# The first mixer's rotation moved into its projection, and small products in another order

## The chip, the cores and the metric

One core of one Trainium2 chip runs the whole program. The time is device microseconds of one execution. Five engines work side by side, each through its own list in order, and wait for one another on semaphores: TensorE (PE; its weight loads are shown as PEld), VectorE (DVE), ScalarE (ACT), GpSimd (POOL) and SyncE (SP), which here only issues transfers. TensorE writes to eight PSUM banks of 128 partitions x 512 values, called PB[0] to PB[7].

## The reference

Two transformer blocks over 256 tokens of width 1024, beside 256 context tokens. The change lies in the first block's token mixer and touches one small product of the second block.

```python
gq, gk, gv, gz, gg, rq, rk, rv, rg = split(h @ w_in)       # _project
log_a = log_sigmoid(gz @ gla_gate_w + gla_gate_b) / 16     # decays of the gated linear attention (GLA)
if rope is not None:                                        # tokens only, not the context
    rq = _apply_rope(rq, rope);  rk = _apply_rope(rk, rope) # a*cos + rotated(a)*sin

# GLA, chunks of 64, both directions
scores = einsum('bhik,bhjk,bhijk->bhij', qc, kc, decay)
o = einsum('bhij,bhjv->bhiv', scores, vc) + einsum('bhik,bhkv->bhiv', qc * exp(b), s)
s = exp(b_end) * s + einsum('bhjk,bhjv->bhkv', kc * exp(b_end - b), vc)
# context state of the retention
s_rf = einsum('bthk,bthv->bhkv', rk_ctx * w, rv_ctx)
# retention, then norms, gates and the output projection
out = concat([o_g, o_r]) @ w_out
x = x + mod[2] * out          # then router, 16 experts, second block
```

The GLA has 4 heads of 64 key values and 128 values, the retention 4 heads of 128 and 128.

## The kernel before, in words

Tokens and context pass through the first projection (`proj1_pairs`) in 14 pairs of output tiles, two pairs to each slab of 512 weight columns. A slab is 2 MB, loaded by SyncE into slot 0 or 1 in turn once the slab two before it has been split. ScalarE and VectorE split each half pair of weights into a high part (`w1_high`) and the rest (`w1_low`), two pairs ahead of their use; TensorE multiplies three times per tile and k (`split_product`, L833 is the line of `mm`, which records every product). Pairs 2 and 3 are GLA values, 4 and 5 retention keys, 6 and 7 retention values, 8 and 9 retention queries, 10 to 13 the two gates. Pairs with values are for tokens and context and have 96 products, the others from 8 on have 48. ScalarE empties the banks of feature-major tiles, VectorE those of the values; the tiles use banks 0 to 3 in turn. Banks 4 to 7 are for everything else.

Between the pairs TensorE also multiplies chunks of the two modulation matrices (`ada_step(n)`: `ada_columns`, 128x2 products of the last chunk, then `ada_rows`, eight products of 32 columns x 512). Chunks 13 to 21 stand between the stages of the mixer. After pair 9 TensorE issues ten decay products (sums of `la`) into banks 4 to 7; ScalarE reads them only after the last tile.

After the projection the order of TensorE is written out by hand: chunk 13, decays within chunks, chunks 14 and 15, context states of the GLA (`kw` x `gv`, 64-column halves), chunk updates (`chunk_update`), chunks 16 and 17, GLA scores (`kd` x `qd`, 64x64), chunk 18, then, once VectorE has written `pg` (gla_step 8), `gv` x `pg`, the chunk-state products (`Sg` x `qe`, 64 rows x 128 columns, 64 moving), chunk 19, the context states of the retention (`kwr` x `rv`), four rotation products (`rot1` x two heads of `rq` or `rk`, banks 6 and 7), chunk 20, retention scores and values, head norms, chunk 21 and the output projection.

Each rotation half is one product of TensorE and three operations of VectorE (times sine out of the bank, which counts up rope_out; the half times cosine; their sum). Banks 6 and 7 alternate, so the third and fourth product wait for VectorE's first operation on the first and second. After the last half VectorE signals rk_ready. Then VectorE multiplies the decayed queries `rqd` by `rq`, head by head, and from the third on scores in turn.

ScalarE writes the retention decays (`decays(hh)`), each between evictions of chunks, and VectorE masks them (`retention_decay(hh)`). GpSimd multiplies `kwr` (the context keys with their decays) in four operations at L791, once retention_decay(3) is done. ScalarE copies the chunk-state products out of banks 4 and 5 (L1800), each as soon as its bank is complete, and VectorE adds `gv` x `pg`. SyncE's loads for the experts start when the output projection is done.

In the second block the gated unit multiplies four groups of 64 columns in each layer (`sg_ps`).

Of the kernel before, what the change touches and what calls it, by code (L numbers as in the profile page):

```python
# [21 lines left out]
ALU = mybir.AluOpType  # L22
AX = mybir.AxisListType

P = 128
T = 256
# [6 lines left out]
NC = T // CH  # L33
GH = RH = 4
# [12 lines left out]

PROJ1 = [0, 512, 2080, 2592, 1568, 1056, 3104]
PARTS2 = [0, 8, 2, 4, 6]
# [77 lines left out]
def build(nc, ap, out):  # L127
    with ExitStack() as ctx:
# [365 lines left out]
        def proj1_pairs():  # L494

            s = float(P) ** -0.5

            def fm(dst, m, func=None):
                return (P, T, None, m % 2 * P, "A", dst[:, m, :], func)  # L500

            def tm(dst, p):
                return [(P, 512, 2 * x, 0, "D", dst[:, 2 * x:2 * x + 2, p * 256:(p + 1) * 256], None)
                        for x in range(2)]
            out = [[fm(gq, m, 0.125) for m in range(2)],
                   tm(gktm, 0)]
            out += [tm(gv, 0) + [(P, T, "turned", m, "A", gk[:, m, :], None) for m in range(2)], tm(gv, 1)]
            out += [[(P, 512, 2, 0, "A", rktm[:, 0:2, p * 256:(p + 1) * 256], s)]
                    + [fm(rk, 2 * p + m, s) for m in range(2)] for p in range(2)]
            out += [tm(rv, p) for p in range(2)]  # L510
            for dst, func in ((rq, None), (sgg, "silu"), (srg, "silu")):
                out += [[fm(dst, 2 * p + m, func) for m in range(2)] for p in range(2)]
            return out
# [8 lines left out]

        PAIR_END = [int(x) for x in np.cumsum([len(g) + (n == 2) for n, g in enumerate(proj1_pairs())])]

        class Tiles:
# [253 lines left out]
        def _(pool):  # L779
# [6 lines left out]
            pool.dma_start(resid[:, :, T:N2], ap["ctx2T"]).then_inc(S("second_in"), 16)  # L786
            pool.wait_ge(S("dec_ready"), 4)
            pool.wait_ge(S("log_steps"), 4)
            for x in range(2):
                for d in range(2):  # L790
                    i_ = nc.gpsimd.tensor_tensor(  # L791
                        kwr[:, x, d, :].rearrange("p (a b) -> p a b", a=4), rktm[:, x, :].rearrange("p (a b) -> p a b", a=4),
                        bc(wk[:, x, d * 4:d * 4 + 4], 2, [P, 4, P]), ALU.mult)
            i_.then_inc(S("kwr_ready"), 1)
            pool.wait_ge(S("mix1_ready"), 2)
# [29 lines left out]
        def _(pe):  # L825
# [125 lines left out]
            for c in range(2):  # L951
                used[c] += (4, 3)[c]
            for p, pair in enumerate(proj1_pairs()):
                pe.wait_ge(S("w_lo_ready"), 2 * p + 2 + LEAD)
                for x, (_, N, tt, col, owner, _, _) in enumerate(pair):
# [12 lines left out]
                    for y in range(1 if tt is None else 2):  # L968
                        for k in range(KT):
# [4 lines left out]
                            else:  # L974
                                c_ = slice((tt + y) * P, (tt + y + 1) * P)
                                m = split_product(PB[t % 4][:, y * 256:(y + 1) * 256],
                                                  (hh1[k][:, c_], h_lo[k][:, c_]), w, k == 0, k == KT - 1)
                    m.then_inc(S("tile_in"), 1)
                    if p == 1 and x == 1:
                        ada_step(5)  # L980
# [17 lines left out]
                if p in PROJ1_ADA:  # L998
                    if p == 4:
                        pe.wait_ge(S("gate_out"), 4)  # L1000
                    ada_step(*PROJ1_ADA[p])
                if p == 9:
                    pe.wait_ge(S("ada_part"), ADA_MIX)
                    pe.wait_ge(S("mod_out"), 5)
                    pe.wait_ge(S("c1_in"), 32)
                    pe.wait_ge(S("la_lg_wk"), 1)
                    c0t, c1t = la[:, 2, :], la[:, 3, :]
                    mm(PB[4][:, 0:256], c1("sufC", P), c0t[:, 0:256], True, False)
                    mm(PB[4][:, 0:256], ones, c1t[:, 0:256], False, True)
                    mm(PB[4][:, 256:512], c1("prefC", P), c0t[:, 256:512]).then_inc(S("decay_ps"), 1)  # L1010
                    mm(PB[5][:, 0:256], c1("sufC", P), c1t[:, 0:256])
                    mm(PB[5][:, 256:512], ones, c0t[:, 256:512], True, False)
                    mm(PB[5][:, 256:512], c1("prefC", P), c1t[:, 256:512], False, True).then_inc(S("decay_ps"), 1)
                    for tt in range(2):
                        mm(PB[6 + tt][:, 0:256], c1("sufS", P), la[:, tt, 0:256])
                        mm(PB[6 + tt][:, 256:512], c1("prefS", P), la[:, tt, 256:512]).then_inc(S("decay_ps"), 1)
# [24 lines left out]
            for d in range(2):  # L1041
                for hh in range(GH):
                    for tt in range(2):
                        m = mm(PB[4][(hh % 2) * 64:(hh % 2) * 64 + 64, (d * 2 + hh // 2) * P:(d * 2 + hh // 2 + 1) * P],
                               kw[:, tt, d * 256 + hh * 64:d * 256 + hh * 64 + 64],
                               gv[:, 2 + tt, hh * P:(hh + 1) * P], tt == 0, tt == 1)
            m.then_inc(S("state_ps"), 1)
# [21 lines left out]
            pe.wait_ge(S("gla_step"), 5)  # L1069
            for hp2 in range(2):  # L1070
                for c in range(NC):
                    for hp in range(2):
                        for d in range(2):
                            a = hp2 * 64
                            col = (((c // 2) * 2 + hp) * 2 + d) * 64
                            m = mm(PB[4 + hp2][(c % 2) * 64:(c % 2) * 64 + 64, col:col + 64],
                                   kd[a:a + 64, d, hp * 256 + c * 64:hp * 256 + c * 64 + 64],
                                   qd[a:a + 64, d, hp * 256 + c * 64:hp * 256 + c * 64 + 64])
                m.then_inc(S("gla_ps"), 1)
            ada_step(18)  # L1080
# [6 lines left out]
            m.then_inc(S("gla_ps"), 1)  # L1087
            for hp2 in range(2):
                a = hp2 * 64
                for hp in range(2):  # L1090
                    for c in range(NC):
                        for d in range(2):
                            m = mm(PB[4 + hp2][:, hp * 256 + c * 64:hp * 256 + c * 64 + 64],
                                   Sg[a:a + 64, d, c, hp, :], qe[a:a + 64, d, hp * 256 + c * 64:hp * 256 + c * 64 + 64],
                                   d == 0, d == 1)
                m.then_inc(S("gla_ps"), 1)

# [9 lines left out]
            m.then_inc(S("ret_ps"), 1)  # L1107
            for n, src in enumerate((rq, rk)):
                for half in range(2):
                    b = 6 + half  # L1110
                    if n:
                        pe.wait_ge(S("rope_out"), half + 1)
                    m = mm(PB[b], c1("rot1", P), src[:, 2 * half:2 * half + 2, :])
                    m.then_inc(S("ret_ps"), 1)
            ada_step(20)
# [313 lines left out]
            for layer in range(2):  # L1429
# [126 lines left out]
                for u, (s_, qt, hh) in enumerate(units):  # L1556
# [5 lines left out]
                    if u == 7:  # L1562

                        pe.wait_ge(S("ln_var"), layer + 2)
                        pe.wait_ge(S("svn_ready"), layer + 2)
                        for g in range(4):
                            for x in range(nf // P):
                                c_ = g // 2 * T + x * P
                                m = mm(PB[5][(g % 2) * 64:(g % 2) * 64 + 64, c_:c_ + P],
                                       sv[:, x, g * 64:(g + 1) * 64], sgw[:, layer, g, :])  # L1570
                        m.then_inc(S("sg_ps"), 1)
# [79 lines left out]
        def _(act):  # L1651
# [73 lines left out]
            n = 0  # L1725
            for p, pair in enumerate(proj1_pairs()):
# [7 lines left out]
                if p == 1:  # L1734
                    ada_out(5)
                for M, N, tt, _, owner, dst, func in pair:
                    if owner == "A":
# [369 lines left out]
        def _(dve):  # L2107
# [115 lines left out]
            w1_low(3)  # L2223
            first_apply(4, 1)
            n = 0
            for p, pair in enumerate(proj1_pairs()):
# [16 lines left out]
                if p == 6:  # L2243
                    modulation(12, [(0, 16, 48)], 7)
                if p == 7:
                    dve.wait_ge(S("log_steps"), 2)
# [58 lines left out]

            retention_decay(3)
            dve.wait_ge(S("gla_ps"), 2)
            for hp2 in range(2):
# [15 lines left out]

            for n, src in enumerate((rq, rk)):
                for half in range(2):
                    dve.wait_ge(S("ret_ps"), 2 * n + half + 2)
                    tmp = tmp1[:, 2 * n + half, :].rearrange("p (a b) -> p a b", a=2)
                    tt(tmp, PB[6 + half][:, :].rearrange("p (a b) -> p a b", a=2), bc(c1("sin1", T), 1, [P, 2, T]), ALU.mult) \
                        .then_inc(S("rope_out"), 1)  # L2330
                    sh = src[:, 2 * half:2 * half + 2, :]
                    link(tt(sh, sh, bc(c1("cos1", T), 1, [P, 2, T]), ALU.mult))
                    i_ = tt(sh, sh, tmp, ALU.add)
            i_.then_inc(S("rk_ready"), 1)
            dve.wait_ge(S("rk_ready"), 1)
# [672 lines left out]
```

## Time and profile before

| | |
|---|---|
| timed runs | 1842.21 us median of 3 (1841.85 to 1842.24) |
| the profiled execution, and its span | 1841.61 us, 1839.7 us |
| TensorE busy, mean granted clock | 1686.2 us (92%), 0.965 |
| VectorE, ScalarE, GpSimd busy | 872.7 (47%), 556.3 (30%), 63.6 us (3%) |
| transfers | 526.57 MB, mean 286 GB/s |
| chain that ended last | PE 66%, DMA 26%, DVE 4%, ACT 2% |

Their ends overlap, since they are pipelined, so the distance from start to start is what one costs, and a group's busy time holds the tail of its last one.

### The profile page before, as it was taken

The page shows a single profiled execution, that of the slowest core. Times are in us where ns is not written, and L with a number is a line of the kernel's source. Part 1 is how long each engine was busy: PE and PEld are TensorE (multiplying, and loading weights), DVE is VectorE, ACT ScalarE, POOL GpSimd, SP SyncE. Part 2 cuts the span into 40 slices and gives each one's busy share as a digit, 9 for nine tenths or more (in the row PEclk, how much of TensorE's full clock was granted, in tenths as well). Part 3 has the DMA queues.
Part 4 walks back from the last instruction along what each step waited for, and adds up shares of the span by engine and source line. Part 5 has one row for each costly group of instructions (what it writes and reads, how often), then busy time and mean ns, then how long its engine had stood idle before and what let it go on. Part 6 is the DMA issues. An engine that isn't in the chain of part 4 may idle for free.

```text
span 1839.7 us, 30483 instructions
## 1 busy us (share of the span) xinstructions
PE 1686.2 (92%) x12978; PEld 1279.9 (70%) x12978; DVE 872.7 (47%) x1603; ACT 556.3 (30%) x975; POOL 63.6 (3%) x116
## 2 busy tenths in 40 slices
PE   6999998899989888888989997988999998989997
PEld 3789776455545555555545555958999887679997
DVE  4313633424552211111111226967777886577776
ACT  3234420512310200000000005545444544454443
POOL 0000000100000000000000000000000000000000
PEclk9999988999999999999999998989999989899999
DMA  9844733799999999999999997363454353535430
GB/s 391 366 174 161 313 145 134 293 426 424 425 424 425 424 425 425 424 425 425 425 424 424 425 425 321 115 248 138 163 183 157 137 207 138 206 138 184 183 137 23
DMA packets 60212, 526.57 MB, mean 286 GB/s; under 512 B 6458, under 2 KB 9786, under 8 KB 22208
## 3 DMA queue, kind: packets, MB, share of 16 engines
q1 hardware_dynamic: 45936, 471.18, 63.1%
q0 software_dynamic: 14160, 53.70, 7.2%
q8 instruction: 91, 1.49, 0.3%
q14 instruction: 25, 0.20, 0.0%
HBM read 523.80 MB, written 1.05 MB: 285 GB/s over the span
## 4 chain that ended last, share of the span: by engine, by line
PE 66%; DMA 26%; DVE 4%; ACT 2%; issue 1%; SPq 0%; DVEq 0%; ACTq 0%
PE bank L833 66%; DMA big<-in_w_exp_down 10%; DMA big<-in_w_exp_up 7%; DMA big<-in_w_exp_gate 7%; DVE big L2115 2%; DMA big<-in_w_ada 1%; DMA big<-in_ada_half 1%; DVE big L2153 0%; DVE big L2823 0%; DVE big L2557 0%; ACT w_hi L1957 0%; SPq L654 0%; ACT big L1899 0%; PE bank L1322 0%; ACT big L2021 0%
## 5 line engine op out<-in xcount | busy, mean ns | idle before, releaser
L833 PE MATMUL bank<-big 128*32 128x352 f32 (+11 forms) x7406 | 996.4, 421 | 124.2 <-DMA big<-in_w_exp_down 33.2
L833 PEld LDWEIGHTS bank<-big 128*32 128x32 f32 (+6 forms) x7406 | 600.1, 145 | 503.9 <-issue 282.3
L833 PE MATMUL bank<-h_lo,w_hi 128*128 128x256 f32 x1552 | 445.1, 287 | 0.0
L833 PE MATMUL bank<-h_hi,w_hi 128*128 128x256 f32 x1408 | 403.3, 286 | 18.7 <-DVE h_lo L2146 12.0
L833 PE MATMUL bank<-h_hi,w_lo 128*128 128x256 f32 x1408 | 403.2, 286 | 0.0
L2115 DVE TENSOR_TENSOR w_lo<-big,w_hi 128x1024 fp32r<-128x1024 f32 x212 | 258.0, 1225 | 137.3 <-ACT w_hi L2083 56.2
L833 PEld LDWEIGHTS bank<-h_lo,w_hi 128*128 128x128 f32 x1552 | 301.0, 194 | 0.7
L833 PEld LDWEIGHTS bank<-h_hi,w_hi 128*128 128x128 f32 x1408 | 273.2, 194 | 23.9 <-issue 14.6
L833 PEld LDWEIGHTS bank<-h_hi,w_lo 128*128 128x128 f32 x1408 | 270.8, 192 | 0.7
L2115 DVE TENSOR_TENSOR big<-big 128x256 f32<-128x256 f32 (+6 forms) x217 | 113.5, 529 | 212.4 <-ACT big L1933 146.6
L2083 ACT ACTIVATE w_hi<-big 128x1024 fp32r<-128x1024 f32 x120 | 126.6, 1055 | 96.9 <-PE bank L833 96.9
L2427 DVE SCALAR_TENSOR_TENSOR big<-bank,big 128x256 f32<-128x256 f32 x128 | 53.1, 478 | 134.9 <-PE bank L833 134.9
L2575 DVE SCALAR_TENSOR_TENSOR big<-bank,big 128x256 f32<-128x256 f32 x72 | 31.9, 480 | 137.7 <-PE bank L833 137.7
L2833 DVE SCALAR_TENSOR_TENSOR big<-bank,big 128x256 f32<-128x256 f32 x144 | 68.6, 481 | 24.7 <-PE bank L833 24.5
L1957 ACT ACTIVATE w_hi<-big 128x1024 fp32r<-128x1024 f32 x64 | 67.2, 1054 | 43.1 <-PE bank L833 43.0
L833 PE MATMUL bank<-w_hi,h_lo 128*128 128x256 f32 x272 | 76.8, 282 | 0.0
L1933 ACT ACTIVATE big<-bank 128x256 f32<-128x256 f32 x32 | 12.3, 383 | 189.5 <-PE bank L833 189.5
L1857 ACT ACTIVATE big<-bank 128x256 f32<-128x256 f32 x16 | 6.1, 382 | 177.0 <-PE bank L833 177.0
L833 PE MATMUL bank<-w_hi,hh 128*128 128x256 f32 x192 | 54.4, 284 | 0.0
L833 PE MATMUL bank<-w_lo,hh 128*128 128x256 f32 x192 | 54.0, 281 | 0.0
L2687 DVE SCALAR_TENSOR_TENSOR big<-big 128x256 f32<-128x256 f32 x128 | 53.1, 489 | 0.0
L833 PEld LDWEIGHTS bank<-w_hi,h_lo 128*128 128x128 f32 x272 | 51.4, 189 | 0.5 <-issue 0.5
(252 smaller groups left out, 1111.0 us busy)
## 6 DMA issues: line engine op xcount, KB each, us to landing
big<-in_w_exp_gate SPq DMA_DIRECT2D x64, 1408.0 KB, 21.6
big<-in_w_exp_up SPq DMA_DIRECT2D x64, 1408.0 KB, 21.7
big<-in_w_exp_down SPq DMA_DIRECT2D x48, 1536.0 KB, 22.9
big<-in_mlp_w SPq DMA_DIRECT2D x32, 2048.0 KB, 7.8
big<-in_w_in SPq DMA_DIRECT2D x17, 2048.0 KB, 12.3
big<-in_u_w POOLq DMA_DIRECT2D x64, 512.0 KB, 9.3
big<-in_w_ada SPq DMA_DIRECT2D x12, 2048.0 KB, 14.5
big<-in_ada_w SPq DMA_DIRECT2D x12, 2048.0 KB, 9.2
```

The costliest lines, as they stand in the source:

```text
L833: return nc.tensor.matmul(o, l, r, start=start, stop=stop)
L1857: A(ye, PB[6][:, 0:256], ACT.Copy).then_inc(S("ye_out"), 1)
L1933: A(c_h1[:, r % 2, u_, :], PB[n % 2][:, 0:T], ACT.Relu).then_inc(S("c_relu"), 1)
L1957: A(proj_split(w_hi, j), proj_unit(layer, j) if j < 28 else w_unit(j - 28), ACT.Copy) \
L2083: A(round_split(w_hi, m), w_unit(m), ACT.Copy).then_inc(S("w_hi_ready"), 1)
L2115: return V.tensor_tensor(o, a, b, op)
L2427: i_ = V.scalar_tensor_tensor(resid[:, t, 0:T], PB[5 + t // 2 % 2][:, (t % 2) * T:(t % 2 + 1) * T], modv[:, 0, 40 + t, 0:1], resid[:, t, 0 ...
L2575: return V.scalar_tensor_tensor(c_x[:, dt, :], src, modv[:, 1, row + dt, 1:2], c_x[:, dt, :], ALU.mult, ALU.add)
L2687: i_ = V.scalar_tensor_tensor(acc[:, m, :], win, sc, acc[:, m, :], ALU.mult, ALU.add)
L2833: return V.scalar_tensor_tensor(resid[:, dt, 0:T], bank[:, 0:T], modv[:, 1 + layer, row + dt, 0:1], resid[:, dt, 0:T], ALU.mult, ALU.add)
```

## The change

1. The slab of the retention queries goes ahead of that of the retention values: pairs 6 and 7 are now the queries, 8 and 9 the values.
2. The rotation is done within the projection, keys first: TensorE issues the four products behind pairs 6, 7 and 8 and within pair 9, VectorE does its operations behind its weight splits of pairs 7, 8 and 9 (two halves there), with the not yet used gate tiles as temporary. TensorE and ScalarE then each have one new wait at pair 10.
3. The decay products come after pair 10 instead of 9.
4. `kwr` is multiplied by VectorE, between retention_decay(3) and the mask products, instead of by GpSimd.
5. Products of 64 rows or 64 columns are put in an order in which neighbours use different rows or columns of the array. The GLA scores and the chunk-state products now signal both their banks at their end.

```diff
-PROJ1 = [0, 512, 2080, 2592, 1568, 1056, 3104]
+PROJ1 = [0, 512, 2080, 1568, 2592, 1056, 3104]
...
+            out += [[fm(rq, 2 * p + m) for m in range(2)] for p in range(2)]
             out += [tm(rv, p) for p in range(2)]
-            for dst, func in ((rq, None), (sgg, "silu"), (srg, "silu")):
-                out += [[fm(dst, 2 * p + m, func) for m in range(2)] for p in range(2)]
+            for dst in (sgg, srg):
+                out += [[fm(dst, 2 * p + m, "silu") for m in range(2)] for p in range(2)]
...
+        ROPE1 = [(rk, 0), (rk, 1), (rq, 0), (rq, 1)]
...
-            pool.wait_ge(S("dec_ready"), 4)
-            pool.wait_ge(S("log_steps"), 4)
-            for x in range(2):
-                for d in range(2):
-                    i_ = nc.gpsimd.tensor_tensor(
...
+            def rope_product(n):
+
+                src, half = ROPE1[n]
+                pe.wait_ge(*tiles.emptied(PAIR_END[4 + n] - 1))
+                if n == 0:
+                    pe.wait_ge(S("c1_in"), 32)
+                elif n == 1:
+                    pe.wait_ge(S("mod_out"), 5)
+                else:
+                    pe.wait_ge(S("rope_out"), n - 1)
+                mm(PB[6 + n % 2], c1("rot1", P), src[:, 2 * half:2 * half + 2, :]).then_inc(S("rope_ps"), 1)
...
+                    if p == 9 and x == 0:
+                        rope_product(3)
...
-                if p == 9:
+                if 6 <= p <= 8:
+                    rope_product(p - 6)
+                if p == 10:
+                    pe.wait_ge(S("rope_out"), 4)
                     pe.wait_ge(S("ada_part"), ADA_MIX)
-                    pe.wait_ge(S("mod_out"), 5)
-                    pe.wait_ge(S("c1_in"), 32)
...
             for d in range(2):
-                for hh in range(GH):
+                for hp in range(2):
                     for tt in range(2):
...
+                        for hh in (2 * hp, 2 * hp + 1):
...
-            for hp2 in range(2):
-                for c in range(NC):
-                    for hp in range(2):
-                        for d in range(2):
...
+            for cp in range(NC // 2):
+                for hp in range(2):
+                    for d in range(2):
+                        for c in (2 * cp, 2 * cp + 1):
+                            for hp2 in range(2):
...
+            m.then_inc(S("gla_ps"), 2)
...
-            for hp2 in range(2):
-                a = hp2 * 64
-                for hp in range(2):
-                    for c in range(NC):
-                        for d in range(2):
+            for hp in range(2):
+                for c in range(NC):
+                    for d in range(2):
+                        for hp2 in range(2):
+                            a = hp2 * 64
                             m = mm(PB[4 + hp2][:, hp * 256 + c * 64:hp * 256 + c * 64 + 64],
                                    Sg[a:a + 64, d, c, hp, :], qe[a:a + 64, d, hp * 256 + c * 64:hp * 256 + c * 64 + 64],
                                    d == 0, d == 1)
-                m.then_inc(S("gla_ps"), 1)
+            m.then_inc(S("gla_ps"), 2)
...
-            for n, src in enumerate((rq, rk)):
-                for half in range(2):
-                    b = 6 + half
-                    if n:
-                        pe.wait_ge(S("rope_out"), half + 1)
-                    m = mm(PB[b], c1("rot1", P), src[:, 2 * half:2 * half + 2, :])
-                    m.then_inc(S("ret_ps"), 1)
...
-                        for g in range(4):
+                        for gp in range(2):
                             for x in range(nf // P):
...
+                                for g in (2 * gp, 2 * gp + 1):
...
+                if p == 10:
+                    act.wait_ge(S("rk_ready"), 1)
...
+            def rope(n):
+
+                src, half = ROPE1[n]
+                sh, tmp = src[:, 2 * half:2 * half + 2, :], sgg[:, 2 * (n % 2):2 * (n % 2) + 2, :]
+                dve.wait_ge(S("ada_ps"), ADA_MIX)
+                dve.wait_ge(S("rope_ps"), n + 1)
+                tt(tmp, PB[6 + n % 2][:, :].rearrange("p (a b) -> p a b", a=2), bc(c1("sin1", T), 1, [P, 2, T]), ALU.mult) \
+                    .then_inc(S("rope_out"), 1)
+                link(tt(sh, sh, bc(c1("cos1", T), 1, [P, 2, T]), ALU.mult))
+                i_ = tt(sh, sh, tmp, ALU.add)
+                if n == 3:
+                    i_.then_inc(S("rk_ready"), 1)
...
+                for x in {7: (0,), 8: (1,), 9: (2, 3)}.get(p, ()):
+                    rope(x)
...
             retention_decay(3)
+            dve.wait_ge(S("dec_ready"), 4)
+            dve.wait_ge(S("log_steps"), 4)
+            for x in range(2):
+                for d in range(2):
+                    i_ = tt(kwr[:, x, d, :].rearrange("p (a b) -> p a b", a=4), rktm[:, x, :].rearrange("p (a b) -> p a b", a=4),
+                            bc(wk[:, x, d * 4:d * 4 + 4], 2, [P, 4, P]), ALU.mult)
+            i_.then_inc(S("kwr_ready"), 1)
```

VectorE's twelve rotation operations behind its GLA sums are taken out.

## Rows read from the trace of the kernel before

**Rows 1.** The chain of waits, 0 to 420 us: start, length, what (xcount).

```profile
81.56 116.92 PE bank L833 x940
...
198.94 20.87 PE bank L833 x224
...
228.89 24.23 PE bank L833 x138
...
377.01 20.81 DMA big<-in_w_exp_gate
```

**Rows 2.** Stretches of the mixer, TensorE: stretch, length, busy (records), clock, DMA share, GB/s.

```profile
209.90:214.25 4.35, 4.35 (x84) 1.00 0.96 369
228.89:232.25 3.36, 3.36 (x16) 0.56 1.00 424
232.25:235.20 2.95, 2.95 (x27) 1.00 1.03 433
235.20:242.60 7.40, 7.40 (x40) 0.50 0.08 33
242.60:244.40 1.80, 1.80 (x9) 0.50 0.00 0
244.40:248.00 3.60, 3.60 (x18) 0.50 0.00 0
248.00:252.07 4.07, 4.07 (x36) 0.89 0.77 233
```

**Rows 3.** TensorE by form (array rows*columns, moving), in stretches: busy us, mean ns.

```profile
L833 PE MATMUL bank<-big 128*128 128x128 f32 x32 | 3.8, 278 | 0.0
...
L833 PE MATMUL bank<-big 64*64 64x128 f32 x48 | 2.5, 273 | 0.0
L833 PE MATMUL bank<-big 128*64 128x128 f32 x32 | 2.0, 277 | 0.0
...
L833 PE MATMUL bank<-big 128*128 128x512 f32 x8 | 4.1, 619 | 0.8 <-DVE big L2115 0.8
...
L833 PE MATMUL bank<-big 32*128 32x256 f32 x8 | 1.1, 400 | 0.0
...
L833 PE MATMUL bank<-big 64*128 64x64 f32 x29 | 6.4, 418 | 0.0
```

**Rows 4.** Timeline, the rotation, 252 to 264 us: start, length, what, idle before.

```profile
253.14 0.69 DVE L2115 TENSOR_TENSOR big<-bank,big 128x512 f32<-128x512 f32 x1 [8.43 <-PE bank L833]
253.74 1.41 DVE L2115 TENSOR_TENSOR big<-big 128x512 f32<-128x512 f32 x2
255.07 0.68 DVE L2115 TENSOR_TENSOR big<-bank,big 128x512 f32<-128x512 f32 x1
...
260.98 2.00 PE L833 MATMUL bank<-big 128*128 128x256 f32 x8 [1.41 <-DVE big L2115]
263.61 12.38 PE L833 MATMUL bank<-big 128*128 128x256 f32 x60 [0.63 <-DVE big L2115]
```

**Rows 5.** Timeline and groups by form, VectorE, GpSimd and ScalarE, 221 to 254 us.

```profile
223.72 4.39 POOL L791 TENSOR_TENSOR big<-big 128x512 f32<-128x512 f32 x4 [56.41 <-DVE big L2115]
224.87 1.17 DVE L2115 TENSOR_TENSOR big<-big 64x256 f32<-64x256 f32 x1
...
L2115 DVE TENSOR_TENSOR big<-big 64x256 f32<-64x256 f32 x1 | 0.4, 423 | 0.0
...
252.27 1.08 ACT L1810 ACTIVATE big<-bank 128x512 f32<-128x512 f32 x2 [3.56 <-PE bank L833]
```

**Rows 6.** Timeline, end of a value pair and a light pair, and the decays.

```profile
160.26 0.29 PE L833 MATMUL bank<-hh,w_hi 128*128 128x256 f32 x1
165.90 0.28 PE L833 MATMUL bank<-hh,w_hi 128*128 128x256 f32 x1
161.56 2.36 DVE L2115 TENSOR_TENSOR w_lo<-big,w_hi 128x1024 fp32r<-128x1024 f32 x2 [0.40 <-ACT w_hi L1704]
171.51 4.48 PE L833 MATMUL bank<-big 128*128 128x256 f32 x20
```

More of the change, by code:

```diff
@@ L786, in _ @@
             pool.dma_start(resid[:, :, T:N2], ap["ctx2T"]).then_inc(S("second_in"), 16)
-            pool.wait_ge(S("dec_ready"), 4)
-            pool.wait_ge(S("log_steps"), 4)
-            for x in range(2):
-                for d in range(2):
-                    i_ = nc.gpsimd.tensor_tensor(
-                        kwr[:, x, d, :].rearrange("p (a b) -> p a b", a=4), rktm[:, x, :].rearrange("p (a b) -> p a b", a=4),
-                        bc(wk[:, x, d * 4:d * 4 + 4], 2, [P, 4, P]), ALU.mult)
-            i_.then_inc(S("kwr_ready"), 1)
             pool.wait_ge(S("mix1_ready"), 2)
@@ L1041, in _ @@
             for d in range(2):
-                for hh in range(GH):
+                for hp in range(2):
                     for tt in range(2):
-                        m = mm(PB[4][(hh % 2) * 64:(hh % 2) * 64 + 64, (d * 2 + hh // 2) * P:(d * 2 + hh // 2 + 1) * P],
-                               kw[:, tt, d * 256 + hh * 64:d * 256 + hh * 64 + 64],
-                               gv[:, 2 + tt, hh * P:(hh + 1) * P], tt == 0, tt == 1)
+                        for hh in (2 * hp, 2 * hp + 1):
+                            m = mm(PB[4][(hh % 2) * 64:(hh % 2) * 64 + 64, (d * 2 + hp) * P:(d * 2 + hp + 1) * P],
+                                   kw[:, tt, d * 256 + hh * 64:d * 256 + hh * 64 + 64],
+                                   gv[:, 2 + tt, hh * P:(hh + 1) * P], tt == 0, tt == 1)
             m.then_inc(S("state_ps"), 1)
@@ L1069, in _ @@
             pe.wait_ge(S("gla_step"), 5)
-            for hp2 in range(2):
-                for c in range(NC):
-                    for hp in range(2):
-                        for d in range(2):
-                            a = hp2 * 64
[L1075 to L1078, printed above, removed]
-                m.then_inc(S("gla_ps"), 1)
+            for cp in range(NC // 2):
[4 more added lines that the diff above has]
+                                a = hp2 * 64
+                                col = ((cp * 2 + hp) * 2 + d) * 64
+                                m = mm(PB[4 + hp2][(c % 2) * 64:(c % 2) * 64 + 64, col:col + 64],
+                                       kd[a:a + 64, d, hp * 256 + c * 64:hp * 256 + c * 64 + 64],
+                                       qd[a:a + 64, d, hp * 256 + c * 64:hp * 256 + c * 64 + 64])
+            m.then_inc(S("gla_ps"), 2)
             ada_step(18)
@@ L1087, in _ @@
             m.then_inc(S("gla_ps"), 1)
-            for hp2 in range(2):
-                a = hp2 * 64
-                for hp in range(2):
-                    for c in range(NC):
-                        for d in range(2):
+            for hp in range(2):
+                for c in range(NC):
+                    for d in range(2):
+                        for hp2 in range(2):
+                            a = hp2 * 64
                             m = mm(PB[4 + hp2][:, hp * 256 + c * 64:hp * 256 + c * 64 + 64],
@@ L1095, in _ @@
                                    d == 0, d == 1)
-                m.then_inc(S("gla_ps"), 1)
+            m.then_inc(S("gla_ps"), 2)
             ada_step(19)
@@ L1565, in _ @@
                         pe.wait_ge(S("svn_ready"), layer + 2)
-                        for g in range(4):
+                        for gp in range(2):
                             for x in range(nf // P):
-                                c_ = g // 2 * T + x * P
-                                m = mm(PB[5][(g % 2) * 64:(g % 2) * 64 + 64, c_:c_ + P],
-                                       sv[:, x, g * 64:(g + 1) * 64], sgw[:, layer, g, :])
+                                for g in (2 * gp, 2 * gp + 1):
+                                    c_ = gp * T + x * P
+                                    m = mm(PB[5][(g % 2) * 64:(g % 2) * 64 + 64, c_:c_ + P],
+                                           sv[:, x, g * 64:(g + 1) * 64], sgw[:, layer, g, :])
                         m.then_inc(S("sg_ps"), 1)
@@ L2323, in _ @@
             i_.then_inc(S("gla_step"), 1)
[L2325 to L2334, printed above, removed]
             dve.wait_ge(S("rk_ready"), 1)
```

## The prediction

> **What bounds the kernel now.** I read the chain of waits first [rows 1]. Between 198.94 us, where the first projection ends, and 377 us it runs over TensorE, with short pieces of ScalarE and VectorE; the first transfer in it comes at 377.01 us, in the experts. So what the first mixer gains or loses ahead of its output projection moves the start of the expert weights and the end of the program one for one; no load is late there. The stretches of that mixer, with the granted clock [rows 2], show two things. TensorE ran at 0.50 of its clock (1.2 GHz) from 235.2 to 248 us, though busy all the time, and at 0.56 from 228.89 to 232.25, after 1.8 us of idling. And in the eight microseconds from 252.07 on it is often idle: the rotation goes back and forth between TensorE and VectorE [rows 4]. Third I read the small products by form [rows 3], to see which run beside each other.
>
> **Products between rows 0-63 and 64-127.** One full-array product of 128 columns costs two records of about 112 ns (32 records in 3.6 us from first start to last, busy 3.8 with the tail). The chunk updates, also 128 columns but alternating between two halves of the array's columns, take 2.5 / 48 = 52 ns a record: two at a time [rows 3]. Products on 32 rows and all 128 columns, in row groups that alternate in part, took 1.1 us for 8 records of 256 columns, where 8 x 224 = 1.8 us would be one after the other: row groups overlap too, weight loads included. The chunk-state products (64 rows, 128 columns, 64 moving) are grouped by row half today, so none of them overlaps except at the one change: 27 records in 2.95 us at clock 1.00, 109 ns each, and 213 ns at 0.50 (29 records busy 6.4 us, the last one's tail of 0.42 included) [rows 2, 3]. The edit alternates the halves, bank 4 and bank 5. I expect two at a time: 64 x 109 / 2 = 3.5 us at full clock, 64 x 213 / 2 = 6.8 at half.
> The Trainium skill (TensorE: Matmul & The Clock Gate, Part 3, The mechanism) says that a weight load overlaps matmuls in flight only where the row group differs. [...]
>
> **The clock in that stretch** decides the size. Before, gv x pg (16 records, 3.4 us at 0.56) had just brought the clock back to 1.00 when the chunk-state products, one at a time on half the rows, ran 2.95 us at 1.00 and then lost it; it stayed at 0.50 through the rest of them, ada chunk 19 (1.8 + 3.6 us) and into the kwr products [rows 2]. Chunk updates and context states, which keep half the array going, ran at 1.00 from 209.9 to 214.25. Alternated chunk-state products have that density. I take: gv x pg 3.4 us at half clock as before (TensorE idles longer ahead of it), then full clock. That gives 3.4 + 3.5 + 2.8 (columns and rows of a chunk, half of 1.8 + 3.6 and a little for the seam) + 3.6 (kwr) = 13.3 us from 228.89, where now 252.07 - 228.89 = 23.2: **-9.9**. If the clock stays at half through: 3.4 + 6.8 + 1.8 + 3.6 + 4.1 = 19.7, **-3.5**. I keep both for the range.
>
> **What goes from after the kwr products.** From 252.07 to 260.98 stand the four rotations, chunk 20 and idle time. After the change only chunk 20 (2.8 us) lies between the kwr products and the scores; ScalarE's state copies (1.1 us [rows 5]) fit beside it. 8.9 - 2.8 = **-6.1**. The scaling of the queries (four VectorE operations of 0.6 us) can then run early, in VectorE's idle time, so the 0.63 us that TensorE waits at 262.98 for the first scored head goes nearly: **-0.5** [rows 4].
>
> **What comes into the projection.** The same four products of 128x512: 8 records busy 4.1 us, some 0.93 us each [rows 3]: **+3.7**; TensorE has no idle time there that would hide them [rows 1]. VectorE takes 3 x 0.65 = 1.93 us a half (253.14 to 255.07) and is mostly idle in the projection [rows 4, 6], so halves 0 and 1 cost nothing; products 2 and 3 wait for rope_out of a half whose VectorE work began at least one value tile (5.7 us) earlier, so they don't stall. The last half is the tight one. Its first operation releases the decays behind pair 10. After a value pair VectorE ends its two weight splits at 3.7 us into the next pair (160.26 to 163.92), then rope(2) 1.93 and the first third of rope(3) 0.65: 6.3 us. Pair 10 is a light one of 5.64 us (160.26 to 165.90) [rows 6]: TensorE waits **+0.7** (0 if the splits end earlier; 2 if VectorE is late by more). ScalarE holds pair 10's evictions until rk_ready, 7.7 us into pair 10, then two evictions and two splits end at about 11.9 on VectorE; pair 12 needs them after pair 10, the wait, the decays (20 records from 171.51, 4.4 us) and pair 11: 16.4 us. Covered with 4 us to spare; the decays' later place itself costs nothing, as ScalarE reads them only after the last tile. The order of weight slabs (queries ahead of values) leaves TensorE's sum as it is; the tightest slab then has two light pairs and one heavy (22 us).
>
> **VectorE ahead of gv x pg.** 228.89 is reached from ada chunk 17 by ScalarE's last decays, VectorE's retention decay, the mask products and four additions into pg [rows 5]. GpSimd's four kwr products (4.39 us from 223.72) run beside these: three of the additions take 1.17 us, the last, without them, 0.42. Moved to VectorE they go: -3 x 0.75 = -2.2; but kwr itself stands ahead of the mask products: 4 x 0.61 = +2.4 (two operations of 128x512 in SBUF end 1.41 us after the first's start, starting 0.6 to 0.7 apart [rows 4]). **+0.2**, between -0.5 and +0.6.
>
> **Small orders.** Context states, halves alternated per product rather than every two: 32 records at 63 ns now, 54 if always two at a time: **-0.3**; they stand ahead of chunk 17 and so on the chain. GLA scores: shorter by a microsecond or so, but behind chunk 18 TensorE then waits for VectorE anyway, as it does now before 228.89: **0**. The gated unit of the second block, 8 products in each of two layers, by the same 9 ns: **-0.3**. Both chunk-state banks are now released together, so ScalarE's two copies (0.6 us each, as rows 5's of the states) and VectorE's two sums (0.65 each) start only at the end, about 2.6 us for a chunk 19 of 2.8: just hidden, **0**.
>
> **The clock elsewhere.** Everything lies some 4 us later, and the column products (128x2, 1.9 us, nearly no work for the array) at 214.25 may now cost the clock as those behind the GLA scores seem to today (the clock is down when gv x pg starts). A following chunk's rows take 3.6 instead of 1.9 us at half clock [rows 2], so the price is 1.7; at even chances **+0.8**.
>
> **Sum:** -9.9 - 6.1 - 0.5 + 3.7 + 0.7 + 0.2 - 0.3 - 0.3 + 0.8 = -11.7. The profiled execution took 1841.61 us (span 1839.7, 1.9 around it), so 1829.9; the median of the timed runs lies 0.6 above it: **1830.5 us**.
>
> **Rivals.**
> 1. The clock stays at half through the chunk-state products and chunk 19: the overlap is there, but 6.4 us less come of it: 1830.5 + 6.4 = 1836.9. For it: a longer idle time ahead of gv x pg, and 55% clock today in this place. Against: the clock did rise at the end of gv x pg today.
> 2. Row halves don't overlap at 128 columns of weights; that stage stays at its 23.2 us and the rest gives -1.8: 1840.4, hardly to be told from no change. Against it the 32-row products.
> 3. Slower: the clock falls at the column products of 214.25 and doesn't come back before the retention scores. Chunks 16 and 17 +3.6, kwr +3.1 (7.2 for 4.1), chunk 20 +2.8 beside rival 1: 1836.9 - 0.8 + 9.5 = 1845.6. It decides as soon as kwr and chunk 20 run at half. Against it: rows of ada chunks and full-array products brought the clock back each time (244.4 to 252.07).
>
> **Chances.** Forecast 0.52, rival 1 0.27, rival 2 0.12, rival 3 0.06, others 0.03. The range, 1827 to 1839, has below it the sum without wait and clock price (1829.0) and 2 us for clock falls behind the mixer that may shift, above it rival 1 with a longer wait. A measurement of this kernel tells about 0.2% (3.7 us) from no change. Faster by more 0.80, within it 0.13, slower 0.07.
>
> **What would show it.** Chunk-state products: 64 records in about 3.5 us, granted clock 1.00 in them. The time from the end of the kwr products to the first retention score: 2.8 us. Between pair 10 and the decays 0.7 us of waiting for VectorE. The pg additions 0.42 each, gv x pg starting as far behind chunk 17 as today (9.1 us). The forecast is wrong if the clock reads 0.50 from gv x pg on, or if these 64 records still start 109 ns apart.

## The result

The changed kernel ran in 1838.74 us (median of 18 executions, 1827.65 to 1845.09), the kernel before beside it in 1842.68 (18, 1837.73 to 1849.69). The ratio is 0.9967, with a 95% interval of 0.9953 to 0.998: 6.1 us less (3.7 to 8.7), where 11.7 less was forecast. The two medians lie 3.9 us apart and the two means 4.8, both within that interval; "less" in the text below goes by the ratio. The sign was as forecast, the size about half of it. The profiled execution took 1831.39 us (span 1829.6), 10.2 less than that of before; it was one of the quicker ones.

TensorE in the changed kernel, by stretch (from, to, length; busy and records; granted clock; DMA share; GB/s). They are: projection, chunk 13 to gv x pg, gv x pg, chunk-state products, chunk 19, kwr products, chunk 20, retention scores to the router, router to the first expert.

```profile
36.83:200.48 163.65, 162.74 (x1293) 1.00 0.59 233
200.48:232.36 31.88, 27.29 (x321) 0.94 0.98 392
232.36:235.75 3.39, 3.39 (x17) 0.56 1.02 435
235.75:239.54 3.79, 3.79 (x66) 1.00 0.49 203
239.54:242.30 2.76, 2.76 (x24) 1.00 0.00 0
242.30:246.14 3.84, 3.84 (x39) 1.00 0.74 230
246.14:248.71 2.57, 2.57 (x25) 1.00 1.02 434
248.71:314.95 66.24, 55.87 (x261) 0.91 0.39 151
314.95:343.14 28.19, 25.21 (x126) 0.84 0.59 248
```

Against [rows 2]: the 10.4 us of chunk-state products have become 3.79, with the clock at 1.00 instead of 0.64, and chunk 19 runs in 2.76 instead of 5.3. From the end of the kwr products to the scores there are 2.57 us of busy TensorE, where the rotation stood in [rows 4].

The same stretches of the kernel before, where no row of it stands above:

```profile
37.94:198.94 161.00, 160.53 (x1284) 0.99 0.59 234
198.94:228.89 29.95, 28.16 (x321) 0.93 0.98 393
...
252.24:260.98 8.74, 6.53 (x32) 1.00 0.39 144
260.98:327.86 66.88, 55.88 (x257) 0.92 0.37 146
327.86:354.53 26.67, 23.70 (x126) 0.88 0.61 261
```

The projection took 2.65 us more here (with no time at half clock in it; before had 3.4 us), the way to gv x pg 1.9 more, the last stretch 1.5 more. So the mixer and the router, from chunk 13 to the first expert, took 142.7 us instead of 155.6.

VectorE's and TensorE's timeline of the changed kernel (start, length, what, idle before):

```profile
173.61 2.36 DVE L2123 TENSOR_TENSOR w_lo<-big,w_hi 128x1024 fp32r<-128x1024 f32 x2 [0.40 <-ACT w_hi L1710]
175.89 0.69 DVE L2123 TENSOR_TENSOR big<-bank,big 128x512 f32<-128x512 f32 x1
176.49 1.41 DVE L2123 TENSOR_TENSOR big<-big 128x512 f32<-128x512 f32 x2
177.82 0.68 DVE L2123 TENSOR_TENSOR big<-bank,big 128x512 f32<-128x512 f32 x1
...
178.56 4.58 PE L828 MATMUL bank<-big 128*128 128x256 f32 x20 [0.44 <-DVE big L2123]
...
230.58 1.72 DVE L2123 TENSOR_TENSOR big<-big 64x256 f32<-64x256 f32 x4
232.36 30.74 PE L828 MATMUL bank<-big 128*128 128x128 f32 x228 [4.59 <-DVE big L2123]
```

The sine product of the last rotation half starts at 177.82, and TensorE waits 0.44 us for its end before the decays. The four additions into pg take 1.72 us together, not three times 1.17 and 0.42 [rows 5]. Ahead of gv x pg TensorE idles 4.59 us.

### The profile page after: what moved, and what is told of

Same layout as the page of the kernel before. It is cut to its first block, busy times and chain, and to the rows that moved or that the text cites. A ratio compares the mean times of both kernels' runs of the same rounds, so it can differ in the third digit from the quotient of the medians.

```text
span 1829.6 us, 30492 instructions
## 1 busy us (share of the span) xinstructions
PE 1678.4 (92%) x12978; PEld 1270.8 (69%) x12978; DVE 872.6 (48%) x1607; ACT 555.7 (30%) x975; POOL 59.2 (3%) x112
## 4 chain that ended last, share of the span: by engine, by line
PE 66%; DMA 26%; DVE 4%; ACT 2%; issue 1%; SPq 0%; DVEq 0%; ACTq 0%
PE bank L828 66%; DMA big<-in_w_exp_down 10%; DMA big<-in_w_exp_up 7%; DMA big<-in_w_exp_gate 7%; DMA big<-in_w_ada 1%; DVE big L2123 1%; DMA big<-in_ada_half 1%; DVE big L2161 0%; DVE big L2843 0%; DVE big L2577 0%; DVE w_lo L2123 0%; ACT w_hi L1965 0%; ACT big L1907 0%; PE bank L1327 0%; DVE big L2447 0%
## 5 line engine op out<-in xcount | busy, mean ns | idle before, releaser
L828 PE MATMUL bank<-big 128*128 128x256 f32 (+11 forms) x7406 | 990.8, 421 | 121.9 <-DMA big<-in_w_exp_down 33.4
L828 PEld LDWEIGHTS bank<-big 128*32 128x32 f32 (+6 forms) x7406 | 592.4, 144 | 500.9 <-issue 286.5
L2123 DVE TENSOR_TENSOR big<-big 128x256 f32<-128x256 f32 (+6 forms) x221 | 113.7, 521 | 213.8 <-ACT big L1941 147.1
L2595 DVE SCALAR_TENSOR_TENSOR big<-bank,big 128x256 f32<-128x256 f32 x72 | 31.9, 481 | 137.9 <-PE bank L828 137.9
```

What stands on the lines that cost most here:

```text
L828: return nc.tensor.matmul(o, l, r, start=start, stop=stop)
L2123: return V.tensor_tensor(o, a, b, op)
L2595: return V.scalar_tensor_tensor(c_x[:, dt, :], src, modv[:, 1, row + dt, 1:2], c_x[:, dt, :], ALU.mult, ALU.add)
```

## The experiments

**What was open.** Of one execution each, the profiles come near the forecast (10.2 us less); over many, half of the gain is missing. Theory C: the granted clock differs from execution to execution, in the chunk-state products above all, and the profiles show one draw of it. Rival F: the spread has another cause. Rival G: the order of the products gives its gain back. Later rivals D and E stand with their runs. Twelve runs were made, four at a time beside the kernel before, each four on another chip: eight kernels with an edit, and the two kernels of the change again.

"Time at half clock" below is 2 x (1 - mean granted clock) x span, since the clock has two levels.

**The kernel before, again** (no edit).

> The kernel before, timed against itself, for the spread of its executions and for the granted clock of each. Theory C (the clock decides execution by execution): its times spread over some 8 us as those of the changed kernel do (1827.65 to 1845.09), and follow the time at half clock, 2 x (1 - mean clock) x span, with about 0.41 us each us, which is the slope over the 18 runs of the changed kernel. Rival F (the spread is something else, such as transfers): no such relation, or a slope far from 0.5. Ratio 1.000 within 0.1% for both.

Measured: 1844.51 us median of 12 (1840.99 to 1848.06), the kernel before beside it 1843.54 (35, 1839.27 to 1851.96), ratio 0.9997 (0.9982 to 1.0011). Over the 35 executions the time follows the time at half clock with a correlation of 0.88, but with 0.29 us per us (over the 12, 0.74 and 0.24); over the 18 of the changed kernel it was 0.95 and 0.41. The relation is as C expects and not as F does, but the slope is not the 0.41 that C expected and lies further from 0.5, so this run alone doesn't rule F out. As I read it, the slope depends on where the clock falls, a stretch that waits for others costing less; no run shows that by itself. The three executions on which I had rested the absolute time (1841.85 to 1842.24) were closer together than the kernel's own spread of 12 us, and at its lower side.

**The changed kernel, again** (no edit), and two single executions more.

> The changed kernel again, for a second profile and more executions beside the kernel before on one chip. Theory C: the median lies between 1836 and 1840, at equal time at half clock it is 8 to 9 us faster than the kernel before, and a median difference smaller than that means that it spends some 5 to 10 us more at half clock; the second profile shows a different set of falls than the first (18.9 us less or more in the mixer is possible). Rival F: the second profile shows the same falls within 3.4 us and a longer span for another cause.

> The changed kernel, a third profile: does the clock hold in the chunk-state products (3.8 us, 0 at half) a third time, or does it fall as with the order alone (7.1 us)? Theory C: in one of a few executions it falls, which brings the mean below the forecast's gain. Rival D: 3.8 us again, and the mixer within 0.5 us of 142.8 us from chunk 13 to the first expert.

> The changed kernel, a fourth profile, for the share of executions in which the clock falls in the chunk-state products (2 held, 1 fell so far). Theory C: either 3.8 us with clock 1.00 or 7.1 at 0.50, nothing between; from chunk 13 to the first expert 143 us in the one case and 147 in the other.

Measured: 1836.98 us median of 12, ratio 0.9962 (0.9945 to 0.9979). The mean time at half clock was 137 us in these and 143 in the first 18, 141 in the 35 of before: not more than before has. At an equal 141 us of it, by a line through each set, the changed kernel is 6 to 7 us faster, not the 8 to 9 expected. So that part of the expectation missed. The two single executions took 1834.85 and 1840.73 us. The second profile (x1_after_again), stretches as above from gv x pg to the kwr products:

```profile
236.39:240.00 3.61, 3.61 (x17) 0.53 0.98 418
240.00:243.78 3.78, 3.78 (x66) 1.00 0.55 230
243.78:246.55 2.77, 2.77 (x25) 1.00 0.00 0
246.55:250.39 3.84, 3.84 (x39) 1.00 0.72 222
```

The third (x2_changed_look), from chunk 13 on:

```profile
202.99:233.17 30.18, 25.60 (x320) 0.98 0.98 395
233.17:236.88 3.71, 3.71 (x16) 0.50 1.01 433
236.88:243.98 7.10, 7.10 (x66) 0.50 0.40 168
243.98:249.21 5.23, 5.23 (x24) 0.51 0.00 0
```

The fourth (x3_changed_look), with the projection first and the last stretch behind:

```profile
40.56:205.75 165.19, 164.28 (x1292) 0.99 0.57 222
...
239.65:246.74 7.09, 7.09 (x66) 0.50 0.39 164
...
324.61:352.83 28.22, 25.24 (x127) 0.84 0.58 248
```

The chunk-state products took 3.8 us in two profiles and 7.1 in two, with nothing between, nearly twice as long at half the clock. From chunk 13 to the first expert it is 142.7 and 143.0 us where the clock held, 147.1 in both where it did not, 155.6 and 155.9 in two profiles of before. In the two that held it there, the clock fell for 3.4 us before that, in the rows of chunks 16 and 17, and the way to gv x pg took 31.9 instead of 30.2 us. So the difference between the two cases is 4.2 us, less than the 6.4 of my two sums. C holds.

What parts the two cases stands in the idle time ahead of gv x pg. Its last 1.5 us in the first profile, in that of the order alone (below) and in the third:

```profile
230.86:232.36 1.50, 0.00 (x1) 0.85 0.97 415
```

```profile
235.58:237.08 1.50, 0.00 (x0) 0.69 0.94 404
```

```profile
231.67:233.17 1.50, 0.00 (x0) 0.62 0.97 415
```

By these clocks it fell 0.4 us ahead of gv x pg in the first, and 0.9 and 1.1 us ahead in the other two (1.2 in the fourth). In the second profile, and in the one with kwr on GpSimd below, this stretch reads 1.00, so it fell only when gv x pg had begun. In these three (the first, the second and the one with kwr on GpSimd) it was back at 1.00 by the start of the chunk-state products or 0.2 us into them; in the three others gv x pg ran at 0.50 throughout and did not bring it back. In the three profiles with the old order and no added products (two of before, one of the rotation alone) TensorE idled 1.8 to 2.1 us there instead of 4.3 to 4.6, and the clock came back every time.

**The rotation alone.** Everything of items 1 to 3 of the change, the rest as before.

```diff
+                if 6 <= p <= 8:
+                    rope_product(p - 6)
...
+                for x in {7: (0,), 8: (1,), 9: (2, 3)}.get(p, ()):
+                    rope(x)
```

> Only the rotation moved (slab order, products and waits in the projection, decays a pair later); the products' order and GpSimd's kwr as before. By the terms of the sum: +3.7 + 0.7 - 6.1 - 0.5 = -2.2 us, so 1840.4. Theory C adds the clock on either side, since the small products still lose it: -5 to +1. Rival G (the change's gain lies in the rotation, the order of products gives back through the clock): -5 or more.

Measured: 1840.64 us, ratio 0.9978 (0.9964 to 0.9992), 4.1 us less than before (1.5 to 6.6). The 2.2 of my terms lie within, G's 5 as well. The profile has the step in two rows (chunk-state products, chunk 20):

```profile
241.18:251.56 10.38, 10.38 (x66) 0.65 0.33 140
...
261.16:263.73 2.57, 2.57 (x24) 1.00 0.94 402
```

The first is as before, the second is the stretch of 8.74 us cut to 2.57.

**The order alone.**

```diff
-            for hp2 in range(2):
-                a = hp2 * 64
-                for hp in range(2):
+            for hp in range(2):
                 for c in range(NC):
                     for d in range(2):
+                        for hp2 in range(2):
+                            a = hp2 * 64
```

(and the GLA scores, the context states and the gated unit, as in the change)

> Only the order of the small products changed. By the terms: -9.9 where the clock is held, -3.5 where it stays at half, -0.6 for the context states and the gated unit: -10.5 or -4.1. Theory C: the mean over executions lies between these, -4 to -8. Rival G: 0 to -2, because the shorter busy time makes the clock fall more often elsewhere.

Measured: 1837.88 us, ratio 0.9958 (0.994 to 0.9975), 7.7 us less (4.6 to 11.1): within C's -4 to -8; G, which expected 0 to -2, falls. Its profile is a draw in which the clock had gone (gv x pg, chunk-state products, chunk 19):

```profile
237.08:240.79 3.71, 3.71 (x16) 0.50 1.03 442
240.79:247.89 7.10, 7.10 (x66) 0.50 0.39 162
247.89:253.18 5.29, 5.29 (x24) 0.50 0.00 0
```

The two parts alone give 4.1 and 7.7 us, together 6.1 or 7.0. Their intervals are 2 to 3 us wide on either side, so that this is not shown to be more than the draws.

**kwr left on GpSimd** (rotation and order only).

> The changed kernel with kwr left on GpSimd (rotation and order only). By my term the move costs 0.2 us: equal within 0.6. If the move explains why rotation alone (-4.2 in the mean) and order alone (-5.9) do not add up to the whole (-6.8), this kernel is 2 to 3 us faster than the changed one. The additions into pg then take 1.17 again and gv x pg starts within 0.3 us of the changed kernel's place behind chunk 17.

Measured: 1836.71 us, ratio 0.9972 (0.9956 to 0.9987), where the changed kernel has 0.9967 and 0.9962. The move of kwr doesn't explain the missing gain, and no effect of it can be told from the times. In its profile the way from chunk 13 to gv x pg takes 31.59 us instead of 31.88. Its profile shows the chunk-state products at 3.89 us with clock 0.97, and the last stretch as short as before:

```profile
239.14:243.03 3.89, 3.89 (x66) 0.97 0.62 261
...
318.46:345.07 26.61, 23.68 (x127) 0.88 0.62 263
```

**Unread products in the idle time ahead of gv x pg.** If the clock decides, keeping TensorE at work there must help although it adds work.

```diff
             ada_step(18)
+            pe.wait_ge(S("rk_ready"), 1)
+            for _ in range(4):
+                mm(PB[6], c1("rot1", P), rk[:, 0:2, :])
```

> The changed kernel with four products that nobody reads (128x512, rot1 x rk, into bank 6) behind chunk 18, where TensorE idled 4.6 us ahead of gv x pg. Theory C (the clock decides): the clock is at 1.00 in gv x pg (1.9 us instead of 3.4) and always in the chunk-state products, so 1.5 us less than the changed kernel where that one held the clock, about 5 less where it did not: mean 1 to 4 us below the changed kernel (about 1834 to 1836.5, where before is 1844). Rival D (what is missing from the forecast lies outside the mixer, in the first 40 us and behind the experts): at most 1.5 us.

Measured: 1832.26 us, ratio 0.9947 (0.9929 to 0.9966): 9.8 us less than before (6.3 to 13.1), 3 to 4 less than the changed kernel, as C expects. The intervals of the two overlap, so these 3 to 4 us aren't told by the times alone from D's 1.5 at most; the run with three filled places, below, goes beyond D. The profile shows the step: gv x pg and the chunk-state products at full clock.

```profile
235.58:237.46 1.88, 1.88 (x18) 1.00 1.06 453
237.46:241.24 3.78, 3.78 (x66) 1.00 0.92 386
```

**The same with the old order of the chunk-state products.** This parts the overlap from the clock.

```diff
-            for hp in range(2):
+            for hp2 in range(2):
+                a = hp2 * 64
+                for hp in range(2):
...
-                        for hp2 in range(2):
-                            a = hp2 * 64
```

> x2_fill_one with the chunk-state products in the old order (all of rows 0-63, then all of rows 64-127). Theory C with my step on the overlap: gv x pg at full clock (1.9 us), then 64 records at 109 ns; the clock falls some 3 to 5 us into them, so the stage takes 9 to 10.4 us instead of 3.8 and chunk 19 5.3 instead of 2.8: 7 to 9 us slower than x2_fill_one in the profile, and 5 to 8 in the mean. Rival E (once the clock is up, the order of the rows matters little, both hold it): 7.0 us in the stage at clock 1.00, chunk 19 in 2.8, so 3.2 us slower.

Measured: 1838.85 us, ratio 0.9975 (0.9966 to 0.9984), 5.2 us behind x2_fill_one by the ratios, each beside the kernel before on its own chip. Gv x pg, the products, chunk 19:

```profile
241.42:243.40 1.98, 1.98 (x16) 1.00 1.01 430
243.40:252.50 9.10, 9.10 (x66) 0.75 0.46 196
252.50:257.79 5.29, 5.29 (x25) 0.50 0.00 0
```

And the same 64 records by form, first in this kernel, then in x2_fill_one (busy us, mean ns):

```profile
L828 PE MATMUL bank<-big 64*128 64x64 f32 x64 | 9.1, 321 | 0.0
```

```profile
L828 PE MATMUL bank<-big 64*128 64x64 f32 x64 | 3.8, 274 | 0.0
```

Though it came in at full clock, the old order lost it after 4.5 us and kept 0.50 through chunk 19; E falls. 3.8 us for 64 records is 55 ns from start to start with the tail taken off, and the old order had 109: two row halves at a time. The order is worth two things, half of the time and the clock behind it, and the second only if the clock is up when the products start. From their start to the end of the kwr products it is 9.10 + 5.29 + 3.99 = 18.4 us in this kernel and 10.4 in x2_fill_one (3.78 + 2.77 + 3.84): 8.0 us, as C expects.

**Before, filled in the same way** (two such products ahead of gv x pg, two and three between the head norms).

```diff
             ada_step(18)
+            for _ in range(2):
+                mm(PB[6], c1("rot1", P), rk[:, 0:2, :])
...
+            for _ in range(2):
+                mm(PB[5], c1("rot1", P), rk[:, 0:2, :])
             pe.wait_ge(S("hn_step"), 2)
             head_squares(4, gn_t)
+            for _ in range(3):
+                mm(PB[5], c1("rot1", P), rk[:, 0:2, :])
```

> The kernel before with unread products in its own idle times: two ahead of gv x pg (1.8 us) and two and three between the head norms. Theory C: the head norms give 2.5 to 4 us as they did in the changed kernel; ahead of gv x pg the clock may hold, but the chunk-state products in the old order lose it again, so 3 to 5.5 us less than before in all, about 1839.5. Rival E: the clock once up is held by them, 8 us or more less than before.

Measured: 1839.41 us, ratio 0.9977 (0.9965 to 0.9988), 4.2 us less, as C says, not E's 8. Gv x pg at full clock, then the old order loses it:

```profile
238.53:240.40 1.87, 1.87 (x17) 1.00 0.92 298
240.40:250.52 10.12, 10.12 (x66) 0.67 0.40 162
```

**Filled in three and in four places.** To x2_fill_one come the products between the head norms, then six ahead of the router:

```diff
             pe.wait_ge(S("tile_out_D"), tiles.owner.count("D"))
+            for _ in range(6):
+                mm(PB[6][:, 0:256], ident, view(PERS + names2["c0"][0], 256))
```

> As x2_fill_one, and two and three such products into bank 5 in the idle times of 2.8 and 3.2 us between the head norms, behind which 10.2 us ran at half clock in both profiles of the changed kernel. Theory C: head squares and the products with tmp1 at full clock, 3 to 5 us less than x2_fill_one, so 1830 to 1833. Rival D: nothing beyond x2_fill_one, or slower by the products' own time.

> x2_fill_three with six more unread products (128x256) ahead of the router, where TensorE idles 3.5 us. Theory C: the clock that is down for 3.4 us around the router products (5.3 us for 16 records) stays up: 1 to 2.5 us less than x2_fill_three, about 1826. Rival D: the same as x2_fill_three within 1 us.

Measured: 1826.46 us median of 6, ratio 0.9918 (0.9903 to 0.9932), and 1825.27 of 6, ratio 0.9915 (0.9895 to 0.9935). The first is 5 us below x2_fill_one, at the upper end of what C expected and not the nothing of D; the mean time at half clock went from 127 to 114 us. The second can't be told from the first by its time: C's 1 to 2.5 us less isn't shown, and D's "the same within 1 us" stands. Its profile shows the step it was made for (retention scores to router, router to expert, in x2_fill_three and then in x3_fill_four):

```profile
258.47:322.26 63.79, 58.34 (x271) 0.97 0.40 157
322.26:349.35 27.09, 24.11 (x126) 0.87 0.61 259
```

```profile
247.93:310.72 62.79, 59.50 (x282) 1.00 0.41 159
310.72:336.14 25.42, 22.44 (x127) 0.93 0.65 277
```

Both beat the kernel before by 15 to 16 us and the changed kernel by 8 to 10, with products whose results nobody reads.

## Why the prediction was off by half

Point by point, in the order of its sum.

- **The clock in that stretch, -9.9: the step that failed.** From gv x pg to the end of the kwr products before took 23.4 and 23.5 us, the changed kernel 13.8 and 14.0 where the clock held and 19.9 twice where it did not: -9.6 or -3.5, both as worked out. But I took the better one into the sum as the likeliest, with rival 1 at half its chance. Its own sign of being wrong, 0.50 from gv x pg on, stood in two of four profiles. With a share of one half the mean is -6.5, and the missing 3.4 us are the largest part of the shortfall of 5.6; four profiles give that share only roughly. The reason given, that the alternated products would hold the clock, is true (x2_fill_one against its old order); what I missed is that they don't raise it, as today's single-file products don't, and that gv x pg, started after 4.3 to 4.6 us of idling instead of 1.8, brings it up in some executions only. The prediction named the longer idle time, under rival 1, and took the half clock in gv x pg "as before" all the same.
- **Overlap of the row halves at 128 columns of weights:** right, 55 ns a record instead of 109. The 64 weight loads of 128 columns, 188 ns each, lie within 3.8 us, where the old order needs 3.1 for 27; at its 109 ns they would take 7.0. So loads to different rows ran side by side too, and rival 2 is out. The Trainium skill (TensorE: Matmul & The Clock Gate, Part 3, The mechanism) says that a weight load overlaps matmuls in flight only where the row group differs; the trace agrees, with 55 ns a record where neighbours differ in it and 109 where they don't. First the changed kernel, then the kernel before at full clock:

```profile
L828 PEld LDWEIGHTS bank<-big 64*128 64x128 f32 x64 | 3.6, 188 | 0.1
```

```profile
L833 PEld LDWEIGHTS bank<-big 64*128 64x128 f32 x27 | 3.1, 190 | 0.1
```

- **After the kwr products, -6.1:** 8.74 us became 2.57, -6.2; the wait ahead of the first values went, -0.6 against -0.5.
- **Into the projection, +3.7 and +0.7:** at an equal 3.4 us of half clock in it the projection takes 165.04 and 165.19 us against 161.00 and 160.90, so +4.2 for a forecast of 4.4; the wait was 0.44 for 0.7.
- **VectorE ahead of gv x pg, +0.2:** the additions took 0.43 us each and kwr took their gain and 0.3 more (31.88 against 31.59 us with kwr on GpSimd).
- **The clock elsewhere, +0.8:** 1.7 us in two of four, as priced. But behind the output projection, where I had put only a spread, all four profiles took 28.2 to 28.3 us against 26.7 and 26.8: +1.5, 9.1 us at half clock instead of 6.4. The rotation alone and the kernel with kwr on GpSimd had 26.7 and 26.6. What puts the clock there one way or the other is open.
- **Small orders, -0.3 and -0.3:** mis-sized. Context states 1.97 us for 2.02 before; the gated unit 1.10 for 1.15 in each layer. Two consecutive products of one half already overlapped their neighbours; there was nearly nothing to gain.
- **The median 0.6 above the profile:** wrong. Three executions within 0.4 us said nothing of a spread of 12 to 17. And one profile of before stands for its mixer well (155.6 and 155.9), one of the changed kernel does not.

Added up: mixer and router -12.9 or -8.7, in the mean -10.8, the projection +4.2, so -6.6; measured -6.1 and -7.0. No large piece is left over, as far as four profiles and two intervals of 2 to 3 us on either side can tell. Rival 1, at -5.3, stood nearer than the forecast; the mean of the two by their observed shares, -8.5, would have been within the first interval (3.7 to 8.7) and still 1.5 to 2.4 us too large.

## What to carry to other kernels

Where a stage's gain depends on the granted clock, work out both levels and forecast their mean, unless the stage ahead already runs at full clock; one profile is one draw. Products on half the rows should alternate their row halves: here the time halved, and a clock that was up stayed up. And idle time of a few microseconds ahead of such a stage is worth filling, even with products nobody reads: here 3 to 4 us in one place (not clear of noise) and 8 to 9 in three, as much as the change itself. The new order goes with it: in the kernel before, seven such products in the same three places gave 4.2 us.

## What the runs showed that I had not expected

Unread work made the program faster: nine products in three places, some 8 us of TensorE's time, cut 8 to 9 us. The same executions show how wide the clock's effect is: the executions of one kernel lay 12 to 17 us apart, with correlations of 0.88 (35 executions) and 0.95 (18) to the time at half clock, and each microsecond at half clock went with only 0.24 to 0.41, not the 0.5 of a TensorE that is the bound throughout; probably since part of it falls where TensorE waits for others. In the four profiles of the changed kernel the clock was up for the chunk-state products where it had fallen in chunks 16 and 17, and down where it had not. The order alone breaks this pattern: there it fell in both places (from chunk 13 to gv x pg 31.5 us, then 0.50). What all six profiles with the new order and nothing added follow is how early the clock fell ahead of gv x pg.
